# A two-layer encoder trunk: norms, turns and half tiles reordered at the ends of the layers

## What was changed

The order of the last four blocks' steps in `LAST_STEPS` is another. In the third product the turn of block 4 stands inside block 3's steps and the later turns move within the next tiles. The second mixer's last two blocks get their roots from ScalarE's `Sqrt` and a reciprocal on VectorE, VectorE makes the low parts of the first three up tiles there, and the last slots are written out one by one. Both mixers' ends make a third first-half tile (`u` = 2). In the first mixer the turn of block 1 moves behind the product of block 3.

```diff
-    "split0 first4 mix4 split1 add4 second4 first5 scale4 split2 mix5 add5 second5 next0 scale5 first6 split3 mix6 add6 second6 next1 scale6 "
-    "first7 split4 mix7 add7 second7 split5 scale7 split6 split7")
+    "split0 first4 mix4 add4 split1 second4 scale4 first5 mix5 add5 split2 next0 second5 scale5 split3 first6 next1 mix6 add6 split4 "
+    "first7 mix7 second6 scale6 add7 split5 second7 scale7 split6 split7")
...
+    BY_POOL = TB - 2
...
         def first(b):                                  # OddFront.scalar; second(b) likewise with root2
...
+            if b >= self.BY_POOL:
+                sc.wait_ge(self.sq1, b + 1)
+                sc.activation(self.var[0][:, b:b + 1], self.ss[0][:, b:b + 1], ACT.Sqrt, bias=self.g.const[:, K_EPS:K_EPS + 1],
+                              scale=1.0 / D).then_inc(self.root1, 1)
...
-        for n in range(self.LAST_SLOT + 11):
+        for n in range(self.LAST_SLOT):
...
-            if n in (self.LAST_SLOT - 1, self.LAST_SLOT, self.LAST_SLOT + 3):
-                split_w(min(n - self.LAST_SLOT + 1, 2))
+            if n == self.LAST_SLOT - 1:
+                split_w(0)
...
+        take_y(TB - 1)
+        first(TB - 1)
+        split_w(1)
+        part_hi("h", 2 * TB - 4)
+        second(TB - 1)
+        part_hi("h", 2 * TB - 3)
+        split_w(2)
+        part_hi("h", 2 * TB - 2)
+        part_hi("h", 2 * TB - 1)
...
-        for b in range(TB):                            # OddFront.gpsimd
+        for b in range(self.BY_POOL):
             for i, squared, ready in ((0, self.sq1, self.iv1), (1, self.sq2, self.iv2)):
-                if b == TB - 1:
-                    up_lo(i)
                 pool.wait_ge(squared, b + 1)
                 self.rsqrt(pool, i, b, ready)
...
-            self.turn_parts(pe, n)
+            if n < self.LAST_SLOT:
+                self.turn_parts(pe, n)
...
         def first(b):                                  # OddFront.vector; second(b) likewise with root2, iv2
+            if b >= self.BY_POOL:
+                dve.wait_ge(self.root1, b - self.BY_POOL + 1)
+                dve.reciprocal(self.rstd[0][:, b:b + 1], self.var[0][:, b:b + 1]).then_inc(self.iv1, 1)
...
+        up_lo(0)
+        first(TB - 1)
+        up_lo(1)
+        part_lo("h", 2 * TB - 4)
+        second(TB - 1)
+        part_lo("h", 2 * TB - 3)
+        up_lo(2)
+        part_lo("h", 2 * TB - 2)
+        part_lo("h", 2 * TB - 1)
...
-                def up_half(u, h):
+                def up_half(u, h, between=None):
                     for k in range(KT):
+                        if between is not None and k == KT // 2:
+                            between()
...
                         if b == 2:                     # mix_blocks
                             pe.wait_ge(o_lo, TB)
                             turn(0, ps[2])
+                        if b == 3:
+                            turn(1, ps[3])
                         if b >= 3:
                             pe.wait_ge(lo_done, b - 2)
-                        turn(b - 1, ps[2 + (b - 1) % 2])
+                            turn(b - 1, ps[2 + (b - 1) % 2])
...
                     turn(TB - 1, ps[2 + (TB - 1) % 2])
+                    pe.wait_ge(lo_done, TB - 1)
+                    pe.wait_ge(up_lo, 3)
+                    up_half(2, 0)
                     pe.wait_ge(lo_done, TB)
...
                     odd.tensor(pe)
-                    odd.turn_parts(pe, odd.LAST_SLOT + 2)
                     pe.wait_ge(odd.h_lo_done, TB)
-                    for u in range(2):
-                        pe.wait_ge(up_lo, u + 1)
-                        pe.wait_ge(odd.exp_done, odd.NG)
-                        pe.wait_ge(odd.copied, odd.NG)
-                        up_half(u, 0)
+                    pe.wait_ge(odd.exp_done, odd.NG)
+                    pe.wait_ge(up_lo, 1)
+                    up_half(0, 0)
+                    odd.turn_parts(pe, odd.LAST_SLOT)
+                    pe.wait_ge(odd.copied, odd.NG)
+                    pe.wait_ge(up_lo, 2)
+                    up_half(1, 0, lambda: odd.turn_parts(pe, odd.LAST_SLOT + 2))
                     odd.turn_parts(pe, odd.LAST_SLOT + 4)
-                    odd.turn_parts(pe, odd.LAST_SLOT + 6)
+                    pe.wait_ge(odd.O_taken, odd.NG)
+                    pe.wait_ge(up_lo, 3)
+                    up_half(2, 0, lambda: odd.turn_parts(pe, odd.LAST_SLOT + 6))
                     pe.wait_ge(odd.h_lo_done, 2 * TB)
...
-                for u in range(2):
+                for u in range(3):
                     up_half(u, 1).then_inc(tile_done, 1)
-                for u in range(2, NT_UP):
+                for u in range(3, NT_UP):
                     up_tile(u)
...
+                        if b == TB // 2 - 1 and q == steps_of(P3) + WHOLE + 3:
+                            out_turn(TB // 2)
                         mm = block_step(q, b)
                     mm.then_inc(o12_done, 1)
-                out_turn(TB // 2)
+                out_turn(TB // 2 + 1)
...
-                        if (i, k) in ((0, 4), (1, 3)):
-                            out_turn(TB // 2 + 1 + i)
-                for b in range(TB // 2 + 3 if ahead else TB // 2 + 1, TB):
-                    out_turn(b)
+                        if (i, k) in ((0, KT - 1), (1, 5)):
+                            out_turn(TB // 2 + 2 + i)
```

More of the change, by code:

```diff
@@ L821, in __init__ @@
         self.o_turned, self.o_hi_done, self.o_lo_done = st.sem("o_turned"), st.sem("o_hi_done"), st.sem("o_lo_done")
+        self.root1, self.root2 = st.sem("root1"), st.sem("root2")
         self.y_done, self.y_taken = st.sem("y_done"), st.sem("y_taken")
@@ L988, in second @@
             sc.activation(self.junk[:], self.x[:], ACT.Square, accum_out=self.ss[1][:, b:b + 1]).then_inc(self.sq2, 1)
+            if b >= self.BY_POOL:
+                sc.wait_ge(self.sq2, b + 1)
+                sc.activation(self.var[1][:, b:b + 1], self.ss[1][:, b:b + 1], ACT.Sqrt, bias=self.g.const[:, K_EPS:K_EPS + 1],
+                              scale=1.0 / D).then_inc(self.root2, 1)
         hi(2)
@@ L1017, in scalar, with gpsimd @@
                 second(n // 4 - 2)
-            if n in (self.LAST_SLOT - 1, self.LAST_SLOT, self.LAST_SLOT + 3):
-                split_w(min(n - self.LAST_SLOT + 1, 2))
+            if n == self.LAST_SLOT - 1:
+                split_w(0)
             for kind, i in self.slot_uses(n):
                 part_hi(kind, i)
-    def gpsimd(self, pool, up_lo):
+        take_y(TB - 1)
[7 more added lines that the diff above has]
+        part_hi("h", 2 * TB - 1)
+    def gpsimd(self, pool):
         pool.memset(self.v_even[:, :, :, HD:VW], 1.0).then_inc(self.ones_set, 1)
@@ L1190, in turn_parts, with vector @@
                 mm.then_inc(self.h_turned, 1)
-    def vector(self, dve):
+    def vector(self, dve, up_lo):
         N_KEY, N_V, N_Q, N_ALL, NG, g = self.N_KEY, self.N_V, self.N_Q, self.N_ALL, self.NG, self.g
@@ L1267, in second @@
         def second(b):
+            if b >= self.BY_POOL:
+                dve.wait_ge(self.root2, b - self.BY_POOL + 1)
+                dve.reciprocal(self.rstd[1][:, b:b + 1], self.var[1][:, b:b + 1]).then_inc(self.iv2, 1)
             dve.wait_ge(self.iv2, b + 1)
@@ L2390, in _ @@
                 if odd:
-                    odd.gpsimd(pool, lo)
-                for u in range(2 if odd else 0, 3):
+                    odd.gpsimd(pool)
+                for u in range(0 if odd else 3):
                     lo(u)
@@ L2431, in up_tile @@
                     pe.wait_ge(up_lo, u + 1)
-                    if odd and u == 2:
-                        pe.wait_ge(odd.O_taken, odd.NG)
-                    elif odd and u == 3:
+                    if odd and u == 3:
                         pe.wait_ge(odd.y_taken, TB)
-                    elif u == 2:
-                        pe.wait_ge(lo_done, TB - 1)
                     elif u == 3:
@@ L2836, in mix_and_norms, with lo_part @@
                     split_h(TB - 1, ps[2 + (TB - 1) % 2])
+                def lo_part(u):
+                    dve.wait_ge(whi_done, u + 1)
+                    dve.tensor_tensor(wlo[u % 3][:], raw_up[u % 2][:], whi[u % 3][:].bitcast(F32), ALU.subtract).then_inc(up_lo, 1)
                 if odd:
-                    odd.vector(dve)
+                    odd.vector(dve, lo_part)
                 else:
```

## What the kernel has to compute

```python
for layer in range(2):
    g = norm_gains[layer]
    h = rmsnorm(x, g[0])
    mix = even_mixer(h, ...) if layer == 0 else odd_mixer(h, ...)   # attention, then @ w_out (1024 x 1024)
    x = x + rmsnorm(mix, g[1])
    h = rmsnorm(x, g[2])
    x = x + rmsnorm(conv_ffn(h, ...), g[3])

def conv_ffn(h, w_in, conv_w, conv_b, w_out):
    u = h @ w_in                                   # 1024 -> 2 * 2816
    u = causal_depthwise_conv3(u, conv_w) + conv_b
    gate, val = jnp.split(u, 2, axis=-1)
    return (jax.nn.gelu(gate, approximate=True) * val) @ w_out

def rmsnorm(x, g):
    return x * lax.rsqrt(jnp.mean(x * x, axis=-1, keepdims=True) + 1e-6) * g
```

## Baseline

| | |
|---|---|
| profiled execution, us | 2424.96 |
| its span, us | 2422.8 |
| TensorE products busy | 2301.6 us, 95% |
| VectorE busy | 1759.8 us, 73% |
| ScalarE busy | 1191.8 us, 49% |
| GpSimd busy | 853.3 us, 35% |
| first mixer's end | about 695 to 790 us of the span |
| first layer's end | about 1400 to 1450 us |
| second mixer's end | about 1716 to 1790 us |
| mean granted TensorE clock in 1716 to 1780 us | 0.92 |

### Its profile

One profiled execution on the slowest core, in us unless ns is written; L12 is line 12 of the kernel. 1 busy time (PEld: TensorE's weight loads), 2 busy tenths in 40 slices (PEclk: granted clock), 3 DMA queues, 4 the chain that ended last, 5 costly groups with the idle time before them and its releaser, 6 DMA issues. The chain is left out here.

```text
span 2422.8 us, 31729 instructions
## 1 busy us (share of the span) xinstructions
PE 2301.6 (95%) x11379; PEld 1927.0 (80%) x11379; DVE 1759.8 (73%) x2652; ACT 1191.8 (49%) x1962; POOL 853.3 (35%) x656
## 2 busy tenths in 40 slices
PE   6899979989899999999999989999889999999998
PEld 5678768889877888888788867788778888887886
DVE  5576677865544788888889865566568888888986
ACT  4457777666542434334444643465433434434453
POOL 2112113301010677887500001132257787880000
PEclk8999989999999999999999999999989999999999
DMA  5101100000142122222473541031122222228435
GB/s 147 36 27 51 29 18 27 27 1 1 54 145 79 54 85 90 80 86 79 143 248 122 167 136 46 23 100 53 63 77 79 79 79 95 79 81 270 154 118 187
DMA packets 189063, 212.85 MB, mean 88 GB/s; under 512 B 14788, under 2 KB 135972, under 8 KB 188908
## 3 DMA queue, kind: packets, MB, share of 16 engines
q1 hardware_dynamic: 184156, 193.51, 25.3%
q10 hardware_dynamic: 4752, 17.30, 1.8%
HBM read 170.83 MB, written 39.94 MB: 87 GB/s over the span
## 5 line engine op out<-in xcount | busy, mean ns | idle before, releaser
L126 PE MATMUL trunk_ps<-l_bhi,l_ahi 128*128 128x512 f32 x528 | 207.7, 393 | 8.1 <-DVE l_blo L2754 8.1
L126 PE MATMUL trunk_ps<-l_blo,l_ahi 128*128 128x512 f32 x528 | 206.7, 391 | 0.0
L126 PE MATMUL trunk_ps<-l_bhi,l_alo 128*128 128x512 f32 x528 | 206.6, 391 | 0.0
L126 PE MATMUL trunk_ps<-l_t_hi,l_s_hi 128*128 128x512 f32 x456 | 177.4, 389 | 0.0
L126 PE MATMUL trunk_ps<-l_t_lo,l_s_hi 128*128 128x512 f32 x456 | 177.4, 389 | 0.0
L126 PE MATMUL trunk_ps<-l_t_hi,l_s_lo 128*128 128x512 f32 x456 | 177.4, 389 | 0.0
L2388 POOL TENSOR_TENSOR l_s_lo<-l_raw,l_s_hi 128x512 fp32r<-128x512 f32 x90 | 160.2, 1788 | 42.6 <-ACT l_s_hi L2296 42.6
L2174 ACT ACTIVATE l_ahi<-l_a 128x512 fp32r<-128x512 f32 x132 | 83.1, 630 | 156.2 <-PE trunk_ps L126 153.5
L2388 POOL TENSOR_TENSOR l_s_lo<-l_w_sum,l_s_hi 128x512 fp32r<-128x512 f32 x76 | 120.0, 1581 | 48.2 <-ACT l_s_hi L2296 48.2
L209 POOL TENSOR_TENSOR wring_w_lo<-wring_raw,wring_w_hi 128x1024 fp32r<-128x1024 f32 x22 | 53.1, 2418 | 229.3 <-ACT wring_w_hi L205 229.3
L126 PEld LDWEIGHTS trunk_ps<-l_bhi,l_ahi 128*128 128x128 f32 x528 | 99.9, 189 | 32.5 <-DVE l_alo L2751 9.2
(11 more groups left out here) (470 smaller groups left out, 6834.8 us busy)
## 6 DMA issues: line engine op xcount, KB each, us to landing
l_draw<-in_ffn_w_out SPq DMA_DIRECT2D x154, 256.0 KB, 2.8
l_raw<-in_ffn_w_in SPq DMA_DIRECT2D x48, 512.0 KB, 4.6
gated_dram<-l_gate_out SPq DMA_DIRECT2D x44, 512.0 KB, 2.6
l_a<-gated_dram SPq DMA_DIRECT2D x88, 256.0 KB, 4.1
wring_raw<-in_even_w_in SPq DMA_DIRECT2D x20, 512.0 KB, 3.9
l_raw_g<-in_ffn_w_in SPq DMA_DIRECT2D x20, 512.0 KB, 3.8
l_raw_v<-in_ffn_w_in SPq DMA_DIRECT2D x20, 512.0 KB, 4.9
l_wt<-in_ffn_w_out SPq DMA_DIRECT2D x22, 256.0 KB, 5.1
```

What stands on the lines that cost most here:

```text
L126: mm = pe.matmul(o, w, m, start=a, stop=z, skip_group_check=onto)
```

## Timing with the edit

Change in run time: -0.71%.

The changed kernel takes 2408.95 us (median of five runs, 2403.25 to 2411.78) against 2427.06 us (median of five, 2420.36 to 2427.83) of the kernel before in the same series: a ratio of 0.9929, 95% interval 0.9915 to 0.9942, or 17 us less, with 14 to 21 us in the interval. That is faster, but by less than the 24 us of the forecast, and above its range (2391 to 2406 us).

What follows compares the result with a forecast made beforehand. The prediction took the kernel as bound by TensorE, busy for 95% of the span. Its terms, 14 + 6.5 + 3 + 0.8 = 24 us, led to 2398 us, with a range of 2391 to 2406 us.

Steps and rivals of the forecast that it cites:

- the gains at the ends: Ends of both mixers, first feed-forward part and kernel: 14 + 6.5 + 3 + 0.8 = 24 us, all on TensorE's path.
- without waits for hundreds of microseconds: Behind the changed ends TensorE was claimed to meet no waits, so the 24 us would be kept.
- the first layer's end: End of the first feed-forward part: split waits of 4.7 us; interleaved, the last split should end about 6.5 us earlier.
- The second mixer's end: Waits of 11.4 us plus about 4 us of slow products there; about 1.5 us of waiting left, 14 us gained.
- The first mixer's end: The 2.4 us wait and 1.6 us of slow products there go, covered by the half tile; net 3 us.
- The wait for the second block's turn: First mixer's end: the 4.0 us wait is not removed; the next turn will wait some 4.8 us instead.
- The very end: End of the kernel: about 0.8 us gained, since the last square no longer stands behind a store.
- The way to a slower kernel: Turns in third product and next tiles stop TensorE 2 us each, drop its clock; token sums delayed: 2431 us; slower 0.02.

## Afterwards

### Why the change brought 17 us and not the 24 of the forecast

**The main cause: what the change gains at each mixer's end is partly given back in the same layer, where TensorE now comes before an operand is ready.** The forecast added up the gains at the ends and took them as kept: behind these places TensorE was to run without waits for hundreds of microseconds. That step failed. Behind each mixer's end the rest of the up-projection takes sums over tokens, and the last of them, `t4`, is split into high and low part behind a chain on VectorE: last split of the norm, token sums, convolution taps, gates. Before, its low part was ready 2.45 us (second layer 2.46 us) ahead of the product that needs it, so no wait stood in the profile. The change made TensorE 4.26 us faster from the first mixer's last turn to the first product of that stage, and 15.7 us faster from the second mixer's last product; the vector chain came 1.15 us later in the first case (73.42 to 74.57 us behind the last turn) and only 9.9 us earlier in the second (98.9 to 89.0 us behind the last product). So TensorE should wait 4.26 − 2.45 + 1.15 = 2.96 us and 15.7 − 9.9 − 2.46 = 3.3 us; the trace has 2.95 and 3.35. Behind both waits its granted clock falls. Windows of 10 us in the changed kernel (span, busy us of TensorE, its weight loads, VectorE, ScalarE and GpSimd with counts, granted clock, DMA share, GB/s):

```profile
850.00:860.00 10.00, 7.90 (x23) 6.28 (x24) 7.47 (x9) 2.67 (x5) 6.45 (x5) 0.66 0.28 97
1836.00:1846.00 10.00, 9.64 (x35) 7.82 (x36) 7.46 (x10) 2.68 (x5) 8.05 (x6) 0.83 0.08 33
```

With the wait that makes 6.0 us in the first layer (from this stage's first product to the first product of the steps behind it, those of the layer's last product, 361.76 us became 367.73) and 5.2 us in the second (366.98): 11.2 us given back. With the split alone moved ahead of the taps of the last tile's value half, both waits were gone, the two stretches fell to 363.7 us, and the time from 2409.4 to 2401.6 us. In the kernel before, the same move left these stretches at 361.76 us. The times alone do not show the cause, since the move made the kernel before some 4 us faster too, in the steps behind; the traces do. About 2 us of each layer did not come back, since the first product of the following steps then waited 1.4 to 1.8 us for VectorE.

**Second miss, a term of the wrong size, the first layer's end: 6.5 us forecast, 2 to 4.5 found in the traces.** The forecast summed TensorE's split waits and the interleaved order with the old durations. But the new order moves a subtraction of GpSimd, the low part of the next layer's weights, onto VectorE's addition for block 5: before it started at 1424.80 us, 2.9 us behind the end of that addition, and now at 1417.06 us, 0.18 us ahead of its start. That addition took 3.28 us instead of 1.23 and ended 1.08 us behind GpSimd's (1420.52 against 1419.44 us). The kernel before, on VectorE and GpSimd:

```profile
1420.66 1.23 DVE L2799 TENSOR_TENSOR l_x1o<-l_x1o,l_h1o 128x1024 f32<-128x1024 f32 x1
1424.80 2.70 POOL L2414 TENSOR_TENSOR l_next_lo<-l_next_raw,l_next_hi 128x1024 fp32r<-128x1024 f32 x1 [235.99 <-ACT l_next_hi L2368]
1426.14 1.29 DVE L2817 TENSOR_TENSOR rest_lo<-trunk_ps,rest_hi 128x512 fp32r<-128x512 f32 x2 [0.85 <-ACT rest_hi L2239]
```

In the changed kernel the split behind the held addition slipped, the turn in block 3's steps waited 2.42 us, and the products behind it took 0.63 us. With the subtraction on VectorE the addition took 1.23 us, the turn waited 0.37 us, and the end up to the second mixer's first rotation took 49.5 us instead of 53.6; against the 55.75 us before that is 6.3 us, about the term's size (8.6 us against the 58.07 us of the old order in the otherwise changed kernel). So most of what it lacked went to two engines that hold each other up. The Trainium skill, page "SBUF — State Buffer", section "SBUF: two separate sides", says that a VectorE operation with two inputs in SBUF and a GpSimd operation that reads SBUF exclude each other for a whole instruction. The traces agree: the held addition has two inputs in SBUF and ended 1.08 us behind GpSimd, nearly its own 1.23 us, while before the split at 1426.14 us, with one input in PSUM, ran inside GpSimd's subtraction (1424.80 to 1427.50 us) and took its usual 1.29 us.

The rest of that end's gain lies where the forecast didn't look: at layer 2's first product TensorE waited 1.6 us instead of 3.0, and from there to the first rotation it took 7.84 us instead of 9.20. With the end put back as before and the rest of the change kept, the kernel took 2416.9 us against 2425.1, 7 to 9 us less gain by times (give or take 5). The 4.5 us of the traces lies inside that; whether more is to be found stays open.

**What held.** The second mixer's end: 14 us forecast, 15.7 found. In the changed kernel TensorE passes from its last mixer products to the tiles and on to the turns with one wait of 1.10 us:

```profile
1747.18 0.61 PE L126 MATMUL trunk_ps<-odd_mhi,odd_o_lo 128*128 128x512 f32 x2
...
1748.90 0.47 PE L126 MATMUL trunk_ps<-odd_act_hi,l_whi 128*128 128x512 f32 x1 [1.10 <-DVE l_wlo L2879]
...
1754.43 0.60 PE L1207 MATMUL trunk_ps<-main_const,odd_h 128*128 128x128 f32 x4
...
1764.36 0.60 PE L1207 MATMUL trunk_ps<-main_const,odd_h 128*128 128x128 f32 x4
```

The first mixer's end: 3 us forecast, 4.3 found behind its last turn against the 59.55 us before, and 2.7 against the 57.94 us that the kernel before took there in another profiled execution, with the early split. The wait for the second block's turn there was expected to move, not to go, and to become 4.8 us; it is 4.08 us, at another block:

```profile
715.86 1.94 PE L2454 MATMUL trunk_ps<-main_const,l_h0m 128*128 128x128 f32 x8 [4.08 <-DVE l_h0m L2666]
```

The very end (0.8 us) is too small to be read: from the last steps' first product to the end the two traces took 225.6 and 226.4 us, and the changed kernel run again 225.4.

**The sum.** The gains in the traces, 4.3 us at the first mixer's end, 2.1 at the first layer's end and 15.7 at the second mixer's, make 22.1 us; less 11.2 us given back that is 10.9. The profiled executions lie 13 us apart; the other 2 us lie in stretches that the change hardly touches, and these scatter by several microseconds. From the start to the first mixer's first turn the eight profiled executions took 696.1 to 702.4 us. From the second mixer's first rotation to its last product, which is the same code in the six executions with the changed mixer, these took 292.0 to 296.5 us; the changed kernel took 292.2 us there at a granted clock of 0.99 (in 1460 to 1740 us), and the slowest of the six 296.5 us at 0.96. The times say 17 (14 to 21); what lies between 10.9 and 17 the traces of single executions do not show. With the early split and the subtraction on VectorE together the kernel took 2398.57 us, ratio 0.9893, 26 us less than before. That it comes near the 24 us of the forecast is in part luck, since the early split alone makes the kernel before some 4 us faster.

The way to a slower kernel that the forecast named, turns inside the third product and the next tiles that stop TensorE for 2 us each, came twice in the first layer (2.42 and 1.96 us), with products of 0.63 us behind. The kernel before waited 2.0 us there twice too, so it did not decide.

### What to carry to other kernels

A microsecond gained on the busiest engine is kept only up to the slack of the next operand that another engine's chain makes; read that slack in the trace of before, as the end of the producer against the start of its first consumer, for some hundred microseconds behind the change, and move the producer along with it. A wait that is not in the profile is no evidence of room: here, with 2.45 us of slack, a gain of 4.3 us was followed by 6.0 us given back in the first layer. And when an order is changed by hand, look at which operations of VectorE and GpSimd fall on each other in the new one, since the old durations hold only as long as they don't.

### What the runs showed of the hardware beyond that

Two input operands in SBUF made the difference for VectorE beside GpSimd: the addition of 128x1024 took 3.28 us beside GpSimd's subtraction of 2.38 us and 1.23 us without it, while in the kernel before a split with one input in PSUM took 1.29 us in the middle of GpSimd's subtraction, as elsewhere.

TensorE did not pay the lower clock behind every wait. Behind the 1.10 us at 1748.90 us and the 1.61 us at layer 2's first product the next products took 0.47 and then 0.39 us, and the granted clock was 1.00 in 1447 to 1457 us; with the 2.99 us wait there before, it was 0.85 in the ten microseconds that follow. The Trainium skill, page "TensorE: Matmul & The Clock Gate", section "What's actually happening", has the two levels of the clock and that activity releases the throttle; the rows agree, with 0.63 and 0.39 us for the same product.

The length of a wait does not settle this by itself. Behind the first mixer's last turn the kernel before waited 2.37 us in two profiled executions (the second with the early split, which comes later); six products ran at 0.63 us behind the first of these waits, none behind the second:

```profile
782.92 0.75 PE L126 MATMUL trunk_ps<-rest_hi,l_whi 128*128 128x512 f32 x1 [2.37 <-DVE rest_lo L2632]
783.47 0.63 PE L126 MATMUL trunk_ps<-rest_lo,l_whi 128*128 128x512 f32 x1
...
777.82 0.50 PE L126 MATMUL trunk_ps<-rest_hi,l_whi 128*128 128x512 f32 x1 [2.37 <-DVE rest_lo L2633]
778.15 0.39 PE L126 MATMUL trunk_ps<-rest_lo,l_whi 128*128 128x512 f32 x1
```

That makes the 1.6 us between 59.55 and 57.94 us.
